# The transposed input of a two-layer decoder comes from the host, and the kernel scales it in place

## What was changed

The host lays down x transposed (`xT`, the tokens of the second tile in reverse order) and it is loaded in two halves between the parts of the first weight matrix. VectorE and ScalarE multiply the eight slices by the norm's weight in place. The 16 transposes go. The rows of x are loaded once, in the layout in which the residual is used later, ahead of the last two weight parts; the squares are taken from them. The masks and the late constants are loaded after four more weight slots. On VectorE the sums of the gate and v weights stand in another order: `v_T3` is made between level 4 and level 5 instead of ahead of level 0, the sums of v's first quarters and the scaling of the router's weights come later. The waits' counts are renumbered to match.

```diff
@@ -360,8 +360,6 @@
-            sp.dma_start(xs[:, 0, :], x[0, 0:P, :]).then_inc(x_in[0], 16)
-            sp.dma_start(xs[:, 1, :], c_turned).then_inc(x_in[1], 16)
...
@@ -385,20 +383,25 @@
             f_cols = cols(hg_w_in[0], 2)
-            for i, ks in enumerate((slice(0, 2), slice(2, 4), slice(4, KD))):
+            for i in range(4):
+                ks = slice(2 * i, 2 * i + 2)
+                if i < 2:
+                    half = slice(4 * i, 4 * i + 4)
+                    sp.dma_start(xT[:, half, :], c_xT[:, half, :]).then_inc(x_in[i], 16)
+                else:
+                    if i == 2:
+                        sp.dma_start(xs[:], c_rows.rearrange("(a p) n -> p a n", p=P)).then_inc(x_natural, 16)
                 sp.dma_start(up_view(MIX0)[:, ks, :], f_cols[:, ks, :])\
-                  .then_inc(part_in[i] if i < 2 else loaded[MIX0 % RING], 16)
+                  .then_inc(part_in[i] if i < 3 else loaded[MIX0 % RING], 16)
             load(MIX0 + 1, up_view(1), cols(hg_w_in[0], 3))
             sp.dma_start(rbw, rel_bias).then_inc(rb_in, 16)
             sp.dma_start(bucket, c_bucket).then_inc(rb_in, 16)
             sp.dma_start(future, c_future).then_inc(rb_in, 16)
-            sp.dma_start(masks, c_masks).then_inc(late_in, 16)
-            sp.dma_start(late[:], c_late).then_inc(late_in, 16)
             for c, j in enumerate((0, 1, 6, 7, 4, 5)):
+                if c == 4:
+                    sp.dma_start(masks, c_masks).then_inc(late_in, 16)
+                    sp.dma_start(late[:], c_late).then_inc(late_in, 16)
                 load(MIX0 + 2 + c, up_view(MIX0 + 2 + c), cols(hg_w_in[0], j))
-            sp.wait_ge(nt_done, 4)
-            sp.wait_ge(ms_ready, 2)
-            sp.dma_start(xs[:], c_rows.rearrange("(a p) n -> p a n", p=P)).then_inc(x_natural, 16)
             for j in range(2):
                 load(MIX0 + 8 + j, rows_view(chunk(MIX0 + 8 + j)), row_half(hg_w_out[0], j))
...
@@ -428,6 +431,8 @@
                         load_down(SPARE, SPARE)
                     for x in range(GRP) if layer else (2, 3, 1):
                         if x != split:
+                            if layer == 0 and x == 3:
+                                sp.wait_ge(sums_ready, 15)
                             sp.wait_ge(*read(first_slot + 2 * x))
                             sp.wait_ge(*read(first_slot + 2 * x + 1))
                             load_pair(x, x, loaded[2 * x])
...
@@ -602,10 +607,15 @@
                     i.then_inc(hT_act, 1)
+            act.wait_ge(setup, 1)
+            act.copy(mark[:, 6:7], ones[:, 0:1])
             act.wait_ge(first_in, 16)
-            for a in range(TT):
-                transposed(2 * a + 2, a, 4 + 2 * a, [(xT, 0)])
             act.wait_ge(x_in[1], 16)
+            for j in range(4, KD):
+                i = act.activation(xT[:, j, :], xT[:, j, :], ACT.Copy, scale=wcol[:, 0, j:j + 1])
+                if j % 2:
+                    i.then_inc(hT_act, 1)
+            act.wait_ge(x_natural, 16)
             act.activation(squares[:, 1, :], xs[:, 1, :], ACT.Square, accum_out=ms[:, 1:2]).then_inc(x_squared, 1)
             act.wait_ge(lb_in, 1)
             act.activation(lbw[:, 2:4, :], lbw[:, 0:2, :], ACT.Exp).then_inc(lb_exp, 1)
...
@@ -1066,9 +1076,12 @@
             dve.wait_ge(first_in, 16)
-            for a in range(TT):
-                transposed(a, a, 4 + 2 * a, [(xT, 0)])
             dve.wait_ge(x_in[0], 16)
+            for j in range(4):
+                i = dve.tensor_scalar(xT[:, j, :], xT[:, j, :], wcol[:, 0, j:j + 1], None, ALU.mult)
+                if j % 2:
+                    i.then_inc(hT_dve, 1)
+            dve.wait_ge(x_natural, 16)
             link(dve.tensor_tensor_reduce(out=squares[:, 0, :], in0=xs[:, 0, :], in1=xs[:, 0, :], scale=1.0,
                                           scalar=0.0, op0=ALU.mult, op1=ALU.add, accum_out=ms[:, 0:1]))
             mean_ready(0, 1, D)
...
@@ -1076,7 +1089,7 @@
             mean_ready(1, 2, D)
             for a in range(TT):
                 dve.wait_ge(rstd_ready, POW_MIX0 + a)
-                dve.tensor_scalar(scale_diag[:, a, :], ident, rstd[:, a:a + 1], None, ALU.mult).then_inc(diag_ready, 1)
+                dve.tensor_scalar(scale_diag[:, a, :], ident[:, ::-1] if a else ident, rstd[:, a:a + 1], None, ALU.mult).then_inc(diag_ready, 1)
             dve.wait_ge(row_done, 1)
             dve.tensor_copy(scale_row, ps[:, 7, 0:T]).then_inc(row_ready, 1)
             dve.wait_ge(row_ready, 1)
...
@@ -1153,22 +1166,16 @@
             tile_sums(hT, h_sums, 0)
             forget_and_keys(2)
             forget_and_keys(3)
-            sum_T1(MIX_G)
             dve.wait_ge(q_done, 2)
             dve.wait_ge(copied, 1)
             add_product(q_part(0, 0), 3, QSCALE, held).then_inc(q_ready, 1)
-            dve.wait_ge(late_in, 2 * 16)
-            for l in range(2):
-                dve.tensor_tensor(wr[:, l], wr[:, l], wcol[:, 3 + l, :].unsqueeze(2).to_broadcast([P, KD, NG + E]), ALU.mult)
-            dve.tensor_scalar(onorm, onorm, 0.5, None, ALU.mult)
-            link(dve.tensor_scalar(kqcol[:, 2:3], kqcol[:, 1:2], QSCALE, None, ALU.mult))
+            sum_T1(MIX_G)
             dve.wait_ge(q_done, 3)
             sum_T2(MIX_Q, 1)
             sum_T34(MIX_Q, 0, 6)
             dve.wait_ge(q_done, 4)
             dve.wait_ge(copied, 3)
             link(add_product(q_part(0, 1), 1, QSCALE, q_part(0, 1)))
-            sum_T1(MIX_V)
             dve.wait_ge(q_done, 5)
             link(add_product(held, 2, QSCALE, held))
             dve.tensor_tensor(q_part(0, 1), q_part(0, 1), held, ALU.add).then_inc(q_ready, 1)
...
@@ -1178,16 +1185,20 @@
             dve.wait_ge(q_done, 6)
             link(add_product(held, 0, QSCALE, held))
             dve.tensor_tensor(q_part(1, 1), q_part(1, 1), held, ALU.add).then_inc(q_ready, 1)
-            dve.wait_ge(sums_ready, 8)
+            sum_T1(MIX_V)
+            dve.wait_ge(sums_ready, 10)
             weight_sum(v_T2, mix_quarter(MIX_V, 1, 1), mix_quarter(MIX_V, 0, 1))
-            dve.wait_ge(vg_done, 2)
-            sum_T34(MIX_G, 0, 10)
-            dve.wait_ge(sums_ready, 11)
-            weight_sum(v_T3, v_T2, mix_quarter(MIX_V, 0, 0))
+            dve.wait_ge(late_in, 2 * 16)
+            for l in range(2):
+                dve.tensor_tensor(wr[:, l], wr[:, l], wcol[:, 3 + l, :].unsqueeze(2).to_broadcast([P, KD, NG + E]), ALU.mult)
+            dve.tensor_scalar(onorm, onorm, 0.5, None, ALU.mult)
+            dve.tensor_scalar(kqcol[:, 2:3], kqcol[:, 1:2], QSCALE, None, ALU.mult)
             dve.wait_ge(q_done, 7)
             add_product(held, 1, -QSCALE, held).then_inc(q_ready, 1)
+            dve.wait_ge(vg_done, 2)
+            sum_T34(MIX_G, 0, 9)
             dve.wait_ge(vg_done, 3)
-            sum_T34(MIX_G, 1, 10)
+            sum_T34(MIX_G, 1, 9)
             dve.wait_ge(copied, 5)
             combined(gate, 0, 0, (0, 0), 4, 3, 0)
...
@@ -1245,8 +1256,10 @@
             combined(gate, 1, 0, (1, 0), 4, 6, 3)
             level(3)
             combined(gate, 1, 0, (1, 0), 6, 7, 6, ALU.subtract)
+            dve.wait_ge(sums_ready, 11)
             weight_sum(v_T4, v_T2, mix_quarter(MIX_V, 1, 0))
             level(4)
+            weight_sum(v_T3, v_T2, mix_quarter(MIX_V, 0, 0))
             gate_silu(0, 0, 0)
             gate_silu(1, 0, 1)
             level(5)
...
@@ -1567,20 +1580,18 @@
                     mm(ps[:, bank, 384:512], ones[:], ones[:])
             pe.wait_ge(setup, 1)
-            keep_busy(9, 0)
-            pe.wait_ge(first_in, 16)
-            for a in range(TT):
-                pe.wait_ge(x_in[a], 16)
-                transposes(a, a, 4 + 2 * a, xs)
+            keep_busy(8, 0)
             for k in range(KD):
-                if k == 0:
-                    pe.wait_ge(hT_dve, 2)
-                if k == KD // 2:
-                    pe.wait_ge(hT_act, 2)
+                if k % 2 == 0:
+                    if k < KD // 2:
+                        pe.wait_ge(hT_dve, k // 2 + 1)
+                    else:
+                        pe.wait_ge(hT_act, k // 2 - 1)
+                if k == KD - 2:
                     pe.wait_ge(diag_ready, 2)
                     mm(ps[:, 7, 0:T], ones[:], scale_diag.rearrange("p a t -> p (a t)")).then_inc(row_done, 1)
                 if k % 2 == 0:
-                    if k < KD // 2:
+                    if k < KD - 2:
                         pe.wait_ge(part_in[k // 2], 16)
                     else:
                         arrived(MIX0)
...
@@ -1638,7 +1649,7 @@
             pe.wait_ge(rb_ready, 1)
             column_product(7, A[0][0], BG[0][0])
             pe.wait_ge(q_ready, 2)
-            pe.wait_ge(sums_ready, 9)
+            pe.wait_ge(sums_ready, 8)
             heads_product(1, A[1][1], BQ[1][0])
             pe.wait_ge(f_exp, 3)
             column_product(4, A[0][1], BG[1][0])
...
@@ -1665,7 +1676,7 @@
                 i.then_inc(lev_done, 1)
```

(20 more changed lines are left out.)

## The program it belongs to

```python
def rms_norm(x, w):
    y = xf * lax.rsqrt(jnp.mean(xf * xf, axis=-1, keepdims=True) + EPS)
    return (y * w.astype(jnp.float32)).astype(x.dtype)

def hgrn2_mixer(h, w_in, lower_bound, o_norm, w_out):
    proj = h @ w_in                       # 1024 x 4096
    q, f_logit, i, g = jnp.split(proj, ...)
    f = lb + (1.0 - lb) * jax.nn.sigmoid(f_logit)
    k = 1.0 - f
    # chunkwise recurrence of 8 heads over q, k, i, log f; gate = silu(g)
    ...
    return (rms_norm(o, o_norm) * gate) @ w_out

for layer in range(2):
    hmix = rms_norm(x, mix_norm[layer])
    x = x + (hgrn2_mixer if layer == 0 else moba_mixer)(hmix, ...)
    x = x + hier_moe(rms_norm(x, ffn_norm[layer]), ...)
```

## Where the time went without the edit

| | before |
|---|---|
| median of 3 runs | 1151.27 us |
| the profiled execution's own time | 1153.55 us |
| its span | 1151.6 us |
| PE busy | 911.8 us (79%) |
| DVE busy | 294.0 us (26%) |
| DMA moved | 446.15 MB, mean 387 GB/s |
| DMA from 5 to 10 us | 382 GB/s |
| DMA from 60 to 80 us | 76 GB/s |
| chain that ended last | DMA 47%, PE 47%, DVE 2% |
| granted TensorE clock, first 180 us | 1.00 |

### Profiler output for the unedited kernel

How to read it: one execution, slowest core, us unless ns; L and a number is a source line. 1 busy time by engine, 2 the same in 40 slices (tenths; PEclk the granted TensorE clock), 3 DMA queues, 4 the chain that set the end, 5 groups by cost and what they waited for, 6 DMA issues and landing times.

```text
span 1151.6 us, 14429 instructions
## 1 busy us (share of the span) xinstructions
PE 911.8 (79%) x6298; PEld 430.5 (37%) x6298; DVE 294.0 (26%) x515; ACT 149.2 (13%) x342; POOL 24.0 (2%) x27
## 2 busy tenths in 40 slices
PE   9999999784949393939899999969394939393988
PEld 8965664231313141413244565523031413141422
DVE  3689772010101010101038657301010101010101
ACT  2012312010101010101022251201010101010101
POOL 1000110000000000000002101000000000000000
PEclk9999999896979797979899999989697979797999
DMA  9924899999999999999999738899999999999996
GB/s 350 393 87 163 343 397 385 434 426 434 427 431 428 431 430 433 430 429 424 422 416 409 297 127 353 361 431 432 431 429 431 429 431 430 434 429 430 425 423 251
DMA packets 39638, 446.15 MB, mean 387 GB/s; under 512 B 3056, under 2 KB 4384, under 8 KB 22432
## 3 DMA queue, kind: packets, MB, share of 16 engines
q1 hardware_dynamic: 38528, 444.29, 92.0%
q10 hardware_dynamic: 1056, 1.06, 0.3%
HBM read 444.28 MB, written 1.06 MB: 387 GB/s over the span
## 4 chain that ended last, share of the span: by engine, by line
DMA 47%; PE 47%; DVE 2%; SPq 2%; issue 1%; ACT 1%; POOL 0%; POOLq 0%; DVEq 0%
DMA ring<-in_moe_w_in 47%; PE ps L1533 46%; SPq L414 2%; PE ps L1536 1%; DMA xs<-in_x 0%; ACT ps L741 0%; DVE work L1208 0%; DVE ring L910 0%; DVE work L1282 0%; DVE work L1138 0%; DVE work L1361 0%; DVE work L1366 0%; ACT work L737 0%; POOL rstd L564 0%; ACT work L844 0%
## 5 line engine op out<-in xcount | busy, mean ns | idle before, releaser
L1533 PE MATMUL ps<-ring,work 128*32 128x512 f32 (+1 forms) x2448 | 429.5, 644 | 204.3 <-DMA ring<-in_moe_w_in 204.3
L1533 PEld LDWEIGHTS ps<-ring,work 128*32 128x32 f32 (+1 forms) x2448 | 147.5, 131 | 462.1 <-issue 460.9
L1533 PE MATMUL ps<-work 64*32 64x512 f32 (+4 forms) x2194 | 293.9, 557 | 3.0 <-DVE work L1366 1.1
L1358 DVE SCALAR_TENSOR_TENSOR work<-work,ps 128x512 f32<-128x512 f32 x16 | 17.3, 1080 | 629.7 <-ACT work L767 629.7
L1533 PEld LDWEIGHTS ps<-work 64*32 64x32 f32 (+3 forms) x2194 | 112.5, 123 | 173.1 <-issue 168.6
L767 ACT ACTIVATE work<-ps 128x512 f32<-128x512 f32 x16 | 17.5, 1093 | 446.9 <-PE ps L1533 446.9
L1533 PEld LDWEIGHTS ps<-work,xs 128*128 128x128 f32 x512 | 58.8, 192 | 15.1 <-issue 15.1
L1533 PE MATMUL ps<-work,xs 128*128 128x128 f32 x512 | 62.8, 279 | 0.0
L1533 PE MATMUL ps<-work,ring 128*128 128x128 f32 (+1 forms) x352 | 53.7, 313 | 0.3 <-DVE work L902 0.3
L1533 PEld LDWEIGHTS ps<-work,ring 128*128 128x128 f32 x352 | 49.6, 191 | 5.4 <-issue 1.6
L774 ACT COPY work<-ps 128x512 f32<-128x512 f32 x32 | 18.7, 585 | 239.3 <-PE ps L1533 239.3
(11 more groups left out here) (163 smaller groups left out, 380.6 us busy)
## 6 DMA issues: line engine op xcount, KB each, us to landing
ring<-in_moe_w_in SPq DMA_DIRECT2D x38, 4096.0 KB, 30.6
ring<-in_moe_w_in SPq DMA_DIRECT2D x50, 2048.0 KB, 15.2
work<-in_moe_w_out SPq DMA_DIRECT2D x24, 4096.0 KB, 32.0
work<-in_moe_w_out SPq DMA_DIRECT2D x8, 2048.0 KB, 16.7
ring<-in_hg_w_in SPq DMA_DIRECT2D x7, 2048.0 KB, 19.9
work<-in_moe_w_out SPq DMA_DIRECT2D x8, 1024.0 KB, 26.3
work<-in_moe_w_out SPq DMA_DIRECT2D x12, 512.0 KB, 27.6
ring<-in_w_kv SPq DMA_DIRECT2D x3, 2048.0 KB, 29.5
```

Of the source, the lines that this page charges most:

```text
L1358: dve.scalar_tensor_tensor(rows, rows, 1.0, hidden_in(it, u, 6), ALU.add, ALU.mult).then_inc(silu_ready, 1)
L1533: return pe.matmul(o, l, r, start=start, stop=stop)
```

## Timing with the edit

New time over old: 1.0027, so close to no change.

The changed kernel is slightly slower: 1155.74 us against 1152.18 us (medians of 22 runs each), a difference of 3.56 us. The recorded ratio of the runs is 1.0027, which is about 3.1 us, with a 95% interval of 1.0019 to 1.0035, or 2.2 to 4.0 us. The time lies outside the predicted range. Its profiled execution took 1155.55 us, with a span of 1152.6 us.

What follows compares the result with a forecast made beforehand. It took TensorE to bound the opening, TensorE and VectorE the mixer to about 190 us, then the expert loads. A gain of 1.75 - 0.5, about 1.3 us, was to give 1149.7 us, range 1146.8 to 1152.6.

Steps and rivals of the forecast that it cites:

- TensorE sets the pace in the mixer: From 8.65 us TensorE alone for 108.06 us, then with VectorE to about 190 us; time saved earlier moves everything behind it.
- The first product at 6.9 us, a gain of 1.75 us: Opening: half of xT lands at 5.5 us, weight part 1.4 us later; first product at 6.9 instead of 8.65 us.
- No new wait and the same rate for the products: After the first product: weight parts 1.4 us apart, two slices take 3.6 us, scales at 15 us precede the seventh slice.
- The moved sum costs about 0.5 us: Levels 4 to 5: a 2.29 us sum meets 1.39 us of VectorE idle time; the wait before level 7 grows 0.5 us.
- The strongest way to the other side: VectorE's new order makes TensorE wait at several levels and expert loads keep their old times or slip: about 1154 us.
- The predicted gain of 1.3 us: Whole kernel: 1.75 us gained in the opening minus 0.5 us given back at the moved sum, about 1.3 us.

## Review

### Why the prediction was wrong

**The main cause.** In the changed kernel TensorE finishes its idle products of ones, small products that only keep it busy, at 4.77 us. It then waits 3.55 us for its first operands and runs the first products at half rate. The granted clock was 0.50 (the 1.2 GHz level) between 9 and 11 us, and the first 48 instructions took 12.29 us. With seven more idle products of ones (14 instructions) and nothing else changed they took 10.60 us, the block of 64 expert products at about 184 us came 1.99 us earlier, and the kernel's ratio to the one before was 1.0006 (0.9992 to 1.0020) instead of 1.0027 (1.0019 to 1.0035). With the order of the weight sums put back as well it was 0.9990 (0.9975 to 1.0004). In the windows from 9 to 11 us there were 3 to 4 instructions per microsecond, against 6 in the kernel before.

**Where the slow time fell before.** In these traces TensorE starts slowly. The changed kernel's 16 instructions of ones took 3.79 us, 0.24 us each; the next 14, in the kernel with more of them, took 1.46 us, 0.10 us each. The Trainium skill, "TensorE: Matmul & The Clock Gate", Part 1, says that the throttled state is the default and that activity releases it, with the two levels 1.2 and 2.4 GHz. The rows of these openings agree. In the kernel before the rate rose during the 16 transposes (7 instructions from 6 to 7 us, 10 from 7 to 8 us), so the first product started at full rate. In the kernel before with a single idle product of ones the transposes took 3.29 instead of 2.69 us, and the first product was at full rate all the same. Without transposes the slow time falls on the products. Whether the changed kernel's 16 instructions never raised the rate, or the idle time of 3.55 us took it away again, is not shown: the added products both lengthened the work and shortened the gap.

**TensorE sets the pace in the mixer.** Right. It ran back to back from the opening to level 7 in both traces, and a lateness of 1.3 to 2.4 us after the opening was found again, within 0.3 us, at 184 us.

**The first product at 6.9 us, a gain of 1.75 us.** This step failed first. The first half of the transposed input was taken to land 4.30 us after its issue, as a tile of the same size had. The scaling that waits for it started 5.78 us after the issue (1.17 to 6.95 us), and 5.0 to 6.0 us after it in the other traces of this opening. The weight part behind it came at about 8.3 us instead of 6.9 us. So removing the transposes and the moves out of PSUM, behind which the first product had started at 8.65 us, brought 0.33 us, and 0.16 to 1.04 us in the four other traces of this opening. In the window from 3 to 4 us the transfers moved 135 GB/s, and 180 to 221 GB/s in those four, against 307 GB/s before. Naming the tensor as the first input did not change it (7.14 us). Why this mix of transfers starts slowly was not settled.

**No new wait and the same rate for the products.** This step failed most. The later waits were foreseen rightly: the row of scales made TensorE wait for nothing. But the prediction priced the first products at the old 7.17 us for 32 instructions and never asked what the engine does in the time the transposes had filled. Even on the predicted arrival times, TensorE would have stood idle from 4.8 to 6.9 us, which the sum did not look at. The clock column of the profile before, 1.00 for the first 180 us, gave no warning. Gaps of 2.8 to 3.7 us came, and the slow products behind them cost 1.7 us in the changed kernel's trace (12.29 against 10.60 us with more idle products) and 2.6 and 2.8 us in two further traces of kernels with the same opening (13.17 and 13.37 us). Whether a gap of 2.1 us after 16 slow instructions would have had a price is not shown: the gap of 1.78 us that had none followed instructions that had already reached the fast rate.

**The moved sum costs about 0.5 us.** The mechanism was right. By the traces the size was too large: the sum of 2.29 us between levels 4 and 5 delayed one product by 0.22 us, and 0.26 us remained at level 7, where the wait of 0.76 us did not grow. With the old order the lateness stayed at 1.69 us from the opening to the experts, so nothing was lost there. The total times point to more. With the sums put back alone the ratio was 1.0010 (0.9996 to 1.0024), against 1.0027 and 1.0022 for the two kernels with the new order and the same opening; with more idle products it was 0.9990 with the old order against 1.0006 with the new one. Both are about 1.7 us, and in both the intervals overlap. So a cost of the order behind 184 us is neither shown nor ruled out.

**The strongest way to the other side.** It was sought in VectorE's order making TensorE wait at several levels, at about 1154 us. The sign came true, but up to 184 us not by that way.

**What adds up and what stays open.** The predicted gain of 1.3 us became a measured loss of 3.1 us (2.2 to 4.0). The forecast of 1149.7 us was also 0.3 us below what its sum gives (1151.27 - 1.3), and it started from 1151.27 us, the median of three runs, where 22 runs gave 1152.18 us; neither explains the miss. The opening is the part that is shown: more idle products lowered the ratio by 0.0016 to 0.0021 with the new order of sums and by 0.0020 with the old one, about 2 us, and the trace has 1.69 us of that in the rate of 48 instructions. What lies beyond the 1.59 us by which the changed kernel was late at 184 us, about 1.5 us, is not accounted for: it may belong to the order of sums, to the expert stages or to the noise. The traces cannot tell. The first load of experts took 25.92 us against 24.47 us before, but 25.52 us in a kernel that differs from the one before only in its idle products, and the lateness of the changed kernel then wandered between 0.8 and 4.5 us until the end.

### What to carry to other kernels

When work is taken off TensorE while it waits for the first transfers, look at the idle time that is left as well as at the work that is gone. The work may have been free, and it may also have been what brought TensorE up to its full rate. Price a transfer in an opening by its own place and neighbours in the queue: the same 512 KB took 4.3 us in one opening and about 5.8 us in another. And with runs that spread over some 6 us, a mark in the trace just ahead of the stages bound by transfers shows where a change of 1 to 2 us arises, which the total does not. One trace is not enough for its size: with the same opening and the same order of sums the mark was 1.59 us late in one trace and 2.64 us in another.

### What the runs showed of the hardware

- The granted clock and the instruction rate can disagree in a trace. With the old order of sums and the same idle opening, the windows from 10 to 12 us say 1.00 and hold 3 to 4 instructions per microsecond; in the changed kernel the same counts stand beside 0.50. The same page of the Trainium skill, "TensorE: Matmul & The Clock Gate", under "Seeing it yourself", warns that the clock events of a trace have been seen to be unreliable; this case agrees.
- The start of the program is slow in the same way, though the column says 1.00: the first 18 instructions of ones took 0.23 us each, and the next 8, in a kernel with more of them, 0.09 us. With these, the transposes behind them took 2.16 instead of 2.69 us, and the first product came 0.37 us earlier.
- An idle time of 1.78 us ahead of the first product, after 30 instructions of ones of which the last ran fast, did no harm in the trace (10.60 us for 48 instructions). Those of 2.84, 3.55 and 3.73 us, after 16 slow ones, were followed by 13.37, 12.29 and 13.17 us. So among these three the loss does not grow evenly with the idle time, and the four do not give a length of idle time from which a loss begins.
